# Experts' rows fetched by indirect transfers, norms by token tile, shorter routing, first expert loaded ahead of routing

**Trace summary.** The page is one execution under the profiler, slowest core; times in us unless marked ns, Lnnn a source line. Parts: engine busy times, 40 slices in busy tenths (PEclk is TensorE's granted clock), DMA queues, the critical chain, the costliest instruction groups (busy, mean ns, idle before and its releaser), DMA issues.

```text
span 2895.7 us, 35279 instructions
## 1 busy us (share of the span) xinstructions
PE 2759.8 (95%) x13205; PEld 2264.0 (78%) x13205; DVE 1605.3 (55%) x2601; ACT 1122.4 (39%) x1854; POOL 53.1 (2%) x99
## 2 busy tenths in 40 slices
PE   6999999999999999999999999999999958999997
PEld 5777878888787788888887877888777847787885
DVE  4435653444555466544445365674544447878787
ACT  4454332222244534422223334333333225555554
POOL 1000000000000000000000001000000100000000
PEclk9999999999999999999999999999999979999998
DMA  5212333322222123432322221211122216666563
GB/s 167 87 59 66 106 98 97 101 92 96 87 88 73 52 84 131 134 100 89 101 97 67 73 87 56 77 59 58 62 96 77 58 58 230 220 203 232 192 227 132
DMA packets 166503, 308.99 MB, mean 107 GB/s; under 512 B 11906, under 2 KB 59138, under 8 KB 165888
## 3 DMA queue, kind: packets, MB, share of 16 engines
q1 hardware_dynamic: 161344, 292.87, 30.5%
q0 software_dynamic: 5056, 14.73, 1.8%
HBM read 302.25 MB, written 4.22 MB: 106 GB/s over the span
## 4 chain that ended last, share of the span: by engine, by line
PE 88%; DVE 6%; ACT 4%; issue 2%; DMA 1%; DVEq 0%; SPq 0%; POOL 0%; ACTq 0%; POOLq 0%
PE bank L730 24%; PE bank L732 23%; PE bank L731 23%; PE bank L1243 4%; PE bank L1079 2%; DVE wlo L1852 2%; PE bank L1106 1%; ACT whi L1330 1%; PE bank L1278 1%; PE bank L903 1%; PE bank L927 1%; PE bank L1093 1%; PE bank L752 1%; PE bank L1279 1%; DMA raw<-in_w 0%
## 5 line engine op out<-in xcount | busy, mean ns | idle before, releaser
L1852 DVE TENSOR_TENSOR wlo<-raw,whi 128x2048 fp32r<-128x2048 f32 (+2 forms) x177 | 399.4, 2259 | 552.5 <-ACT whi L1330 552.0
L730 PE MATMUL bank<-whi,nThi 128*128 128x512 f32 (+1 forms) x1408 | 581.4, 413 | 3.7 <-DVE wlo L1852 2.2
L1330 ACT ACTIVATE whi<-raw 128x2048 fp32r<-128x2048 f32 (+2 forms) x177 | 333.5, 1886 | 601.2 <-PE bank L732 595.7
L732 PE MATMUL bank<-whi,nTlo 128*128 128x512 f32 (+1 forms) x1408 | 553.4, 393 | 0.0
L731 PE MATMUL bank<-wlo,nThi 128*128 128x512 f32 (+1 forms) x1408 | 551.9, 392 | 0.0
L730 PE MATMUL bank<-nThi,whi 128*128 128x512 f32 x864 | 341.9, 396 | 0.7 <-DVE nTlo L1882 0.7
L732 PE MATMUL bank<-nThi,wlo 128*128 128x512 f32 x864 | 338.3, 392 | 0.0
L731 PE MATMUL bank<-nTlo,whi 128*128 128x512 f32 x864 | 338.2, 391 | 0.0
L730 PEld LDWEIGHTS bank<-whi,nThi 128*128 128x128 f32 x1408 | 276.6, 196 | 74.3 <-issue 25.1
L732 PEld LDWEIGHTS bank<-whi,nTlo 128*128 128x128 f32 x1408 | 276.2, 196 | 55.5
L731 PEld LDWEIGHTS bank<-wlo,nThi 128*128 128x128 f32 x1408 | 277.4, 197 | 45.3
(11 more groups left out here) (406 smaller groups left out, 4008.4 us busy)
## 6 DMA issues: line engine op xcount, KB each, us to landing
raw<-in_w SPq DMA_DIRECT2D x202, 512.0 KB, 4.2
raw<-in_w_in SPq DMA_DIRECT2D x144, 512.0 KB, 4.6
raw<-in_w_ffn_in SPq DMA_DIRECT2D x88, 512.0 KB, 4.5
raw<-in_w_ffn_out SPq DMA_DIRECT2D x44, 512.0 KB, 4.0
raw<-in_w_out SPq DMA_DIRECT2D x24, 512.0 KB, 4.7
raw<-in_w_gate SPq DMA_DIRECT2D x24, 512.0 KB, 4.2
raw<-in_w_branch SPq DMA_DIRECT2D x12, 512.0 KB, 4.6
raw<-in_w_mem_kv SPq DMA_DIRECT2D x8, 512.0 KB, 4.8
```

Of the source, the lines that this page charges most:

```text
L730: nc.tensor.matmul(o, lh, rh, start=first, stop=False)
L732: return nc.tensor.matmul(o, ll, rh, start=False, stop=last)
L1330: return nc.scalar.activation(whi[:, s, 0:width], raw[:, s, 0:width], ACT.Copy)
L1852: return v.tensor_tensor(wlo[:, s, 0:width], raw[:, s, 0:width], whi[:, s, 0:width].bitcast(F32), ALU.subtract)
```

**Old kernel.**

| what | value |
|---|---|
| time, median of 3 (lowest to highest) | 2905.41 us (2901.99 to 2909.22) |
| the profiled execution: time, span | 2897.47 us, 2895.7 us |
| granted TensorE clock, mean | 0.979 |
| busy: PE, PEld, DVE, ACT, POOL | 95%, 78%, 55%, 39%, 2% |
| chain that ended last: PE, DVE, ACT, issue, DMA | 88%, 6%, 4%, 2%, 1% |
| gather products (L1243), all 1088 | 129.2 us busy, 281 ns each |
| splits in the expert stage, VectorE to `wlo` (L2649), 51 | 116.6 us busy, 2286 ns each |
| DMA moved | 308.99 MB, 107 GB/s over the span |

**Reference program.**

```python
def hier_moe(xn, w_group, b_group, w_sub, b_sub, w1, w3, w2):
    gl = t @ w_group + b_group                     # 4 groups
    g_w, g_sel = lax.top_k(softmax(gl), 1)
    sl = (t @ w_sub + b_sub)[g_sel]                # 4 experts of the group
    top_p, top_e = lax.top_k(softmax(sl), 2)
    combine = g_w * top_p / sum(top_p)             # at expert 4 * g_sel + top_e
    for e in range(16):
        hid = jax.nn.silu(t @ w1[e]) * (t @ w3[e])    # 1024 -> 512
        out = out + combine[:, e:e + 1] * (hid @ w2[e])  # 512 -> 1024
...
h = h + merged @ w_out
h = h + hier_moe(rmsnorm_2(h, g_ffn), ...)
return rmsnorm_2(h, g_final)
```

**Change tried.**

- The normed rows are stored to device memory (`xn_rows`); for each chunk four products with 2 columns give each slot its token number and weight, GpSimd issues an indirect transfer that fetches the 128 rows, and TensorE turns them with eight transposes.
- The slot's weight is multiplied in as the expert's output is rounded; the turned one-hots come from one VectorE comparison; sums go over eight banks in place of three.
- Norms, turns and routing products of the expert stage, and the last norm, go by token tile.
- Routing has fewer, wider VectorE operations, and the counts before a slot are summed on TensorE.
- The first chunk takes expert 0 in every case, loaded ahead of routing; all six units have a buffer of their own, and rows of weights go to partitions as (p k) in place of (k p).
- The last chunk is written out apart from the loop.

```diff
-                    sp.dma_start(dst, w[e, :, k + k0:k + k0 + nk // 2, :]).then_inc(raw_full[s], 16)
+                full = raw_full[(u + j) % RING] if j < 3 else s_rawx[j - 3]
+                for k0 in (0, nk // 2):
+                    dst = raw_of(u, j)[:, k0 * width:(k0 + nk // 2) * width].rearrange("p (k n) -> p k n", n=width)
+                    sp.dma_start(dst, w[e, :, k + k0:k + k0 + nk // 2, :]).then_inc(full, 16)
+            sp.wait_ge(sum_done, 2 * TOK)
+            for j in range(3, 6):
+                expert_unit(j, 0)
+            for j in range(3):
+                sp.wait_ge(split_done, u + j - 2)
+                expert_unit(j, 0)
             sp.wait_ge(placed, 1)
-            chunks = sp.value_load(ids[0:1, CHUNKS:CHUNKS + 1], min_val=SEQ * 2 // P, max_val=CHUNKS - 1)
-            e = expert_of(0)
-            for j in range(5):
-                expert_unit(j, u, e)
-            with sp.Fori(0, chunks) as i:
-                e = expert_of(i)
-                after = expert_of(i + 1)
-                expert_unit(5, u + 6 * i, e)
-                for j in range(5):
-                    expert_unit(j, u + 6 * i + 6, after)
+            last = sp.value_load(ids[0:1, CHUNKS:CHUNKS + 1], min_val=SEQ * 2 // P - 1, max_val=CHUNKS - 2)
+            with sp.Fori(0, last) as i:
+                e = sp.value_load(ids[0:1, bass.ds(i + 1, 1)], min_val=0, max_val=EXPERTS - 1)
+                for j in range(6):
+                    sp.wait_ge(split_done, u + 6 * i + j + 1)
+                    expert_unit(j, e)
...
+            for t in range(TOK):
+                pool.wait_ge(xn_done, TOK * (2 * LAYERS + 1) + t + 1)
+                rows(xn_rows[t * P:t * P + P, :], xnl[2][:, t, :], s_xn)
+            pool.wait_ge(ones_done, 1)
+            pool.wait_ge(s_xn, 16 * TOK)
+            def gather(i):
+                pool.wait_ge(gid_done, i + 1)
+                pool.tensor_tensor(ahead[:, 0:1], ones[:, 0:1], ones[:, 0:1], ALU.mult)
+                pool.drain()
+                pool.indirect_dma_start(out=xg[:, :], out_offset=None, in_=xn_rows[:, :],
+                                        in_offset=bass.IndirectOffsetOnAxis(ap=gid[:, 0:1], axis=0)).then_inc(s_xg, 16)
+            gather(0)
+            pool.wait_ge(placed, 1)
             rows(og[:, :], A["g_final_2"].partition_broadcast(P), s_g)
+            last = pool.value_load(ids[0:1, CHUNKS:CHUNKS + 1], min_val=SEQ * 2 // P - 1, max_val=CHUNKS - 2)
+            with pool.Fori(0, last) as i:
+                gather(i + 1)
...
+            route(0)
+            turn_tile(2 * LAYERS + 1, 2, 4)
+            route(1)
+            turn_tile(2 * LAYERS + 1, 3, 4)
+            route(2)
+            route(3)
...
+            def slot_ids(i, before):
...
-            def turn_hot(i):
-                free(5, i)
+                pe.wait_ge(weights_set, 1)
+                free(5, before)
+                at_i = slice(i, i + 1) if isinstance(i, int) else bass.ds(i, 1)
                 for t in range(TOK):
-                    last = nc.tensor.transpose(bank[5][:, t * P:t * P + P], hot[:, t, :], ident[:, :])
+                    last = nc.tensor.matmul(bank[5][:, 0:2], hot[:, t, :], idw[:, t, at_i, :].rearrange("p c w -> p (c w)"),
+                                            start=t == 0, stop=t == TOK - 1)
                 last.then_inc(bank_full[5], 1)
-            def into(i, n):
-                for b in (2, 3):
-                    free(b, n)
-                for j in range(4):
-                    hi, lo = parts(U, j)
-                    pe.wait_ge(split_done, U + 6 * i + j + 1)
-                    b = j // 2
-                    if j % 2 == 0:
-                        free(b, i)
-                    for kk in range(4):
-                        k = 4 * (j % 2) + kk
-                        last = product(bank[b][:, :], xghi[:, k, :], xglo[:, k, :],
-                                       hi[:, kk * 512:kk * 512 + 512], lo[:, kk * 512:kk * 512 + 512],
-                                       k == 0, k == KT - 1)
-                    last.then_inc(bank_full[b] if j % 2 else first_half, 1)
-            def scatter(i):
-                free(7, i)
-                free(5, i)
-                for j in range(8):
-                    t, half, b = j // 2, j % 2, 2 + j % 3
-                    free(b, (3 * i - 2 if b == 4 else 4 * i - 2) + j // 3)
-                    cs = slice(half * 512, half * 512 + 512)
+            def turn_rows(i, before):
+                pe.wait_ge(s_xg, 16 * (i + 1))
+                for half in range(2):
+                    free(2 + half, before)
+                    for k in range(4):
+                        last = nc.tensor.transpose(bank[2 + half][:, k * P:k * P + P], xg[:, 4 * half + k:D:KT], ident[:, :])
+                    last.then_inc(bank_full[2 + half], 1)
...
+            def scatter(i, before):
+                free(7, 2 * i - 1)
+                pe.wait_ge(hott_done, i)
+                for j, b in enumerate(SCATTER):
+                    t, cs = j // 2, slice((j % 2) * 512, (j % 2) * 512 + 512)
+                    free(b, before(b))
                     nc.tensor.matmul(bank[b][:, :], hotT[:, t * P:t * P + P], yhi[:, cs], start=True, stop=False)
                     nc.tensor.matmul(bank[b][:, :], hotT[:, t * P:t * P + P], ylo[:, cs], start=False, stop=True)\
                         .then_inc(bank_full[b], 1)
             def turn_hidden(i):
-                free(1, i + 1)
-                free(4, 3 * i)
+                free(1, use(i, 1, 2 * i))
...
+            def chunk(i, more_follow=True):
+                into(i, 0)
+                into(i, 1)
+                if more_follow:
+                    slot_ids(i + 1, use(i, 1, 2 * i))
+                into(i, 2)
+                into(i, 3)
+                if not isinstance(i, int):
+                    scatter(i, lambda b: 2 * i + (1 if b == 5 and more_follow else -1 if b in (4, 6, 7) else 0))
+                turn_hidden(i)
+                if more_follow:
+                    turn_rows(i + 1, use(i, 1, 2 * i + 1))
+                outof(i)
+            slot_ids(0, 0)
...
+            def first_best(src, best, hot):
                 link(v.tensor_reduce(each(best, 1), src, AX.X, ALU.max))
                 link(v.tensor_tensor(each(hot), src, over(each(best, 1)), ALU.is_ge))
-                link(v.tensor_scalar(each(seen, 1), rt[:, hot, :, 0:1], -1.0, 1.0, ALU.mult, ALU.add))
-                for j in range(1, 4):
-                    link(v.tensor_tensor(rt[:, hot, :, j:j + 1], rt[:, hot, :, j:j + 1], each(seen, 1), ALU.mult))
-                    link(v.tensor_tensor(each(seen, 1), each(seen, 1), rt[:, hot, :, j:j + 1], ALU.subtract))
-            first_best(sl[:, :, 0:4], 2, 3, 4)
+                link(v.tensor_tensor(each(hot), each(hot), rank4[:, :].unsqueeze(1).to_broadcast([P, TOK, 4]), ALU.mult))
+                link(v.tensor_reduce(each(4, 1), each(hot), AX.X, ALU.min))
+                link(v.tensor_tensor(each(hot), each(hot), over(each(4, 1)), ALU.is_equal))
+            first_best(sl[:, :, 0:4], 2, 3)
             v.tensor_tensor(each(0), sl[:, :, 0:4], over(each(2, 1)), ALU.subtract).then_inc(shifted, 1)
+            link(v.tensor_tensor(grouped(ep[:, 4, :, :]), grouped(sl[:, :, 4:20]), by_group(3), ALU.mult))
+            link(v.tensor_reduce(each(6), grouped(ep[:, 4, :, :]).rearrange("p t g e -> p t e g"), AX.X, ALU.add))
+            first_best(each(6), 10, 11)
+            link(v.scalar_tensor_tensor(out=each(7), in0=each(11), scalar=PICKED, in1=each(6), op0=ALU.mult,
+                                        op1=ALU.add))
+            first_best(each(7), 12, 13)
+            link(v.tensor_tensor(each(4), each(11), each(13), ALU.add))
+            v.tensor_tensor(grouped(ep[:, 2, :, :]), by_expert(4), by_group(3), ALU.mult).then_inc(member, 1)
...
+            u, U, N = place["uses", "moe"], STATIC_UNITS, c.n["nhi"]
+            for b in (1, 0):
+                dve.wait_ge(bank_full[b], u[b])
+            count = bank[1][:, 0:EXPERTS]
+            link(v.tensor_tensor(ch[:, 0, :], count, least[:, :], ALU.is_ge))
+            for n in range(1, TOK):
+                ins = v.scalar_tensor_tensor(out=ch[:, 0, :], in0=count, scalar=float(n * P), in1=ch[:, 0, :],
+                                             op0=ALU.is_gt, op1=ALU.add)
+                if n < TOK - 1:
+                    link(ins)
+            ins.then_inc(bank_free[1], 1)
+            dve.wait_ge(bank_free[1], u[1])
+            link(v.tensor_tensor(tri16[:, :, :], tri16[:, :, :],
+                                 ch[:, 0, :].unsqueeze(1).to_broadcast([P, EXPERTS, EXPERTS]), ALU.mult))
+            link(v.tensor_reduce(ch[:, 1, :], tri16[:, :, :], AX.X, ALU.add))
+            v.scalar_tensor_tensor(out=ep[:, 3, :, :], in0=ch[:, 1, :].unsqueeze(1).to_broadcast([P, TOK, EXPERTS]),
```

(189 more changed lines are left out.)

484 lines of the change are left out of this document (171 added, 313 removed).

**After the run.** Faster: a run takes 2.2% less time than it did.

| | before | after |
|---|---|---|
| time, median (lowest to highest) | 2903.70 us (2899.28 to 2909.22), 4 runs | 2839.99 us (2826.86 to 2846.04), 4 runs |
| the profiled execution: time, span | 2897.47 us, 2895.7 us | 2846.04 us, 2844.2 us |
| mean granted clock | 0.979 | 0.966 |

The ratio is 0.9775, 95% interval 0.9753 to 0.9797: the changed kernel is 2.25% faster, 64 us. The prediction was 106 us, to 2800 us.

The account below looks back on a forecast made before the run. TensorE was taken to bound the expert loop before, VectorE, near 24 us a chunk, after. Savings of 60 (loop) + 28 (ahead of it) + 4 (second chunk) + 14 (tail) = 106 us off 2905 gave 2800 us, between 2776 and 2838.

Parts of the forecast that it names:

- The loop's period: Expert loop: the time per chunk falls from 29.63 us to 25.3 us, saving 14 x 4.3 = 60 us.
- the step to the second chunk: Start of the expert loop: going from the first chunk to the second saves some 4 us.
- its slack of about 8 us: Expert loop: the indirect fetch of a chunk's rows can take about 8 us before it holds the chunk.
- the rival of the prediction: Expert loop: fetch lands later than its slack, each chunk held 8.5 us more, 2919 us; chance of slower 0.04.
- The stretch ahead of the loop: From the last sum into x to the first turn of hidden values, 79 us: that turn comes about 28 us sooner.
- The first fetch: Ahead of the loop: fetching the first chunk's rows adds some 7 us for row numbers, issue and landing.
- Norms and turns run mostly under the last projection: Ahead of the loop: norms and turns mostly overlap the last projection; part of the 28 us, no size of its own.
- The shorter VectorE chain: Ahead of the loop: the routing chain has roughly half the operations; part of the 28 us, no size of its own.
- both DMA waits for the first expert's weights: Ahead of the loop: with the first expert in place both waits go, one of them 8.2 us; part of the 28 us.
- The tail: Last turn of hidden values to the end, 38.8 us: last fetch goes, norms follow sums by tile, about 14 us saved.

**Why the prediction was wrong.**

The direction was right and the size was not: 64 us of the 106 came. The main cause of the gain is the one that was named, TensorE's 7.41 us of one-hot products in each of 15 periods. With those products put back alone, as idle arithmetic of the same number and shape, the changed kernel took 2911.5 us against 2903.6 us before (ratio 1.0029), and its period went from 26.5 to 31.15 us, against 29.8 us before. Putting them back cost 69.7 us of the loop, 20.7 more than the change had saved there: TensorE, busy 39.9 of 40 us before, was then busy 38.3, as it waited for VectorE's one-hots and sums into x.

**The loop's period (forecast 25.3 us, measured 26.4 over 14 periods; 49 us saved in place of 64 with the step to the second chunk).** The work of TensorE (put at 23.3 us a chunk, measured 23.0 without the fetches) and of VectorE (put near 24, measured 23.1) was about right. What failed is the length of the indirect fetch: it was put at 7 us ahead of the loop, and the loop's sum had no wait for it, as it was taken to fit its slack of about 8 us. From the row number to the turn of the fetched rows 11.1 us pass, made up of 2.2 us for a one-column GpSimd operation, about 0.8 us to the issue and 7.9 us to the rows' turn, and TensorE waits about 2.1 us a chunk (25.1 us in 12 waits). So the slack was about right, and the fetch is longer than it. TensorE loses more behind the wait, where the one fetch looked at closely shows some 3.4 us at half clock; the granted clock in the loop was 0.91 to 0.96 in nearly all 40 us stretches, where it was 1.00 before. With the loop's fetches left out the period was 24.7 us and the clock 1.00. Of the 1.8 us that this took off a chunk, 0.9 are idle time of TensorE (2.6 us a chunk down to 1.7) and 0.9 its slower work (23.9 us down to 23.0). At 24.7 us VectorE and TensorE were each busy 93% of the time and waited for each other: that is the bound, with some waits left, that the prediction had put at 24 to 25.3 us. So the rival of the prediction, a late fetch, did happen, at 1.8 us a chunk and not at 8.5.

**The stretch ahead of the loop (forecast 28 us sooner, measured none: 2.1 us gained behind the last sum into x, 2.3 us lost ahead of it).** This is two thirds of the error. Two terms were mis-sized.
- The first fetch was put at 7 us and took 17.3. GpSimd's drain ahead of it alone took 8.4 us. With one more fetch made earlier, while GpSimd idled, that drain took at most 2.4 us and the first real fetch 6.1 us, and the first turn of hidden values came 62.8 us after the last sum in place of 76.7. So the drain's cost belongs to the first use, not to what runs beside it. The Trainium skill's GPSIMD Engine Reference, section "Instruction dispatch", says that the first call of freshly loaded code on this engine pays a load of about 6 us with no instruction visible for it; the 8.6 us in which GpSimd shows no work but its drain fit that in kind, though they are longer, and no run here shows whether they are a load of code.
- "Norms and turns run mostly under the last projection" held for the first tile only: the turns of the other three and the 96 routing products with 20 columns ran behind the last product of the projection, and the products were not priced. The routing values were complete 19.3 us behind the last sum before and 22.0 us behind it after, so the stage became later where it was to become earlier. With the 24 wide products of before put back they came after 17.4 us: the products' form cost 2 to 5 us (the same code took 19.3 to 22.3 us in five traces), and with them the norm, turns and rounding of the last tile filled the first 8.3 us. With the short products TensorE was busy throughout the 22 us. The shorter VectorE chain from there to the row numbers did save: 17.4 us, where the chain to the expert numbers took 21.9 before. From there to the first turn of hidden values 37.4 us passed, 17.3 of them the fetch, and 37.6 before: nothing was left of what the vanished waits for weights gave. TensorE was granted half clock from near 2347 to 2400 us, as it was granted 0.50 to 0.69 between 2350 and 2380 before. At half clock 72 of the 96 products came at steps of 0.21 us and the others at 0.11, so the low clock added an estimated 7 us to them (72 times 0.10).

Turns placed into the projection had a price of their own, also missing from the sum. Up to the sixth sum into x nothing was lost: it came 16.3 us after the fourth in both kernels. Ahead of the last 12 products of the projection TensorE then waited 1.14 us for the first tile's normed rows and turned them in 0.85 us, so the last sum came 2.3 us late. That is read from the trace; no run moved these turns.

**What was right.** That both DMA waits for the first expert's weights would go came true: its units were in place, and nothing waited for them. The tail was forecast to shrink by 14 us and shrank by 12.9 (38.8 to 25.9 us). How much of it came from the gather left out of the last chunk, and how much from the order of the last norms, was not tried.

**What to carry to other kernels.**

Work taken off a saturated engine pays until the next wait. When products are traded for a transfer that depends on the iteration's own data, price the path from index to first use (here 11 us, and 17 us the first time) against the slack between them, not only the engine time that is saved. Use a costly first-time instruction once in an idle stretch ahead of its first critical use. Lay out tile by tile what really runs "under" the preceding stage, the last tile by itself: here it was the turns of one tile of four, and they held the stage that they were placed in by 2.3 us.

**What the runs showed of the hardware.**

- The GpSimd operation on one column, 128x1, took 2.21 us where a VectorE split ran beside it and ended with it, and 0.18 us at 2413.93, where VectorE stood between splits:

```profile
2413.93 0.18 POOL L664 TENSOR_TENSOR ahead<-ones 128x1 f32<-128x1 f32 x1 [19.47 <-DVE gid L2636]
```

The Trainium skill's SBUF — State Buffer, section "SBUF: two separate sides", states that VectorE with two SBUF inputs and a GpSimd operation that reads SBUF take a shared pair of ports in turns, each for its whole instruction; the split has two such inputs (the raw and the rounded weights), and the trace agrees.
- A float32 product that is not a turn shows as two instructions in the trace (1920 for 960 products), a float32r product as one (24 records for the 24 routing products of a tile).
- A wait of 2.53 us inside a nearly full stream was followed by some 3.4 us at half clock (eight turns in 1.84 us against 1.04, products at steps of 0.42 us against 0.23). With the wait taken away, by leaving out the fetches or by filling it with products, the granted clock of the loop was 1.00.
- The drain ahead of the kernel's first indirect transfer took 7.8 to 8.4 us, ahead of later ones 2.4 us at most.
